# Adding a product's four banks to the residual rows in one VectorE instruction

## What was changed

In all chunks but the last, the two additions of a product, of two banks each, become one instruction over four banks. It waits for both halves of the product and signals `y_added` by two. The last chunk keeps the two additions.

```diff
+            def add_four(m, k):
+                tick = K7 * m + k
+                row, dst = acc_rows(m, k, 0)
+                four = acc[:, row:row + 4, OUT_OF[k][1] * 512:OUT_OF[k][1] * 512 + 512]
+                bank = first_bank(m, k) * 512
+                if m < 2 and k in (0, 3):
+                    for x in range(row, row + 4):
+                        dve.wait_ge(acc_loaded[x], 16)
+                if k in (1, 4):
+                    dve.wait_ge(s["y_added"], 2 * tick)
+                if k == 5:
+                    dve.wait_ge(s["y_added"], 2 * (tick - 2))
+                dve.wait_ge(s["y_ready"], 2 * tick + 2)
+                dve.tensor_tensor(four, heads(c.banks[:, bank:bank + 2048]), four, ALU.add).then_inc(s["y_added"], 2)
+
...
                 if m % 2 and k == 5 and m + 1 < CHUNKS:
                     zs_cut_lo(m // 2 + 1)
+                if m < CHUNKS - 1:
+                    add_four(m, k)
+                    continue
                 add(m, k, 0)
-                if m == CHUNKS - 1 and k == 6:
+                if k == 6:
                     root(0, 8, 12)
                 add(m, k, 1)
```

## The computation

```python
def ffn(h, w_up, w_down):
    return jnp.square(jax.nn.relu(h @ w_up)) @ w_down

xp = xp + ffn(rmsnorm(xp, norm_ffn_g[l]), w_up[l], w_down[l])
y_prompt = rmsnorm(xp, norm_f_g)
```

## Where the time went without the edit

| | us |
|---|---|
| median of 3 runs (2373.47 to 2377.32) | 2376.34 |
| the profiled execution's own time | 2378.51 |
| its span in the profile | 2376.8 |
| PE busy | 2297.5 (97%) |
| DVE busy | 1587.5 (67%) |
| ACT busy | 1003.3 (42%) |
| POOL busy | 779.8 (33%) |
| PE, DVE and POOL busy in 2028 to 2068 (40 us) | 39.90, 37.26, 15.40 |
| PE, DVE and POOL busy in 2068 to 2108 (40 us) | 40.00, 29.24, 17.70 |

### One profiled run, no edit

How to read it: one execution, slowest core, us unless ns; L and a number is a source line. 1 busy time by engine, 2 the same in 40 slices (tenths; PEclk the granted TensorE clock), 3 DMA queues, 4 the chain that set the end, 5 groups by cost and what they waited for, 6 DMA issues and landing times.

```text
span 2376.8 us, 34154 instructions
## 1 busy us (share of the span) xinstructions
PE 2297.5 (97%) x12708; PEld 2100.6 (88%) x12708; DVE 1587.5 (67%) x2317; ACT 1003.3 (42%) x1959; POOL 779.8 (33%) x663
## 2 busy tenths in 40 slices
PE   7999999999899999969999999999999999999995
PEld 5999999999888888769999999999888888888884
DVE  6536564487676666586657644644678877897788
ACT  5333332211344344246667666766622322222233
POOL 4000001000122333254464543343534443434342
PEclk9999999999899999989999999999999999999998
DMA  5022334331655544337654543463452313231303
GB/s 181 27 81 89 103 101 143 118 106 45 221 177 157 152 134 133 120 116 243 191 173 136 179 134 122 133 212 125 158 183 80 98 43 98 82 90 44 98 27 142
DMA packets 304056, 296.72 MB, mean 125 GB/s; under 512 B 41212, under 2 KB 243296, under 8 KB 300556
## 3 DMA queue, kind: packets, MB, share of 16 engines
q1 hardware_dynamic: 303892, 294.54, 39.5%
HBM read 205.15 MB, written 89.44 MB: 124 GB/s over the span
## 4 chain that ended last, share of the span: by engine, by line
PE 50%; DVE 4%; ACT 1%; issue 1%; POOL 1%; DVEq 0%; ACTq 0%; POOLq 0%
PE bank L120 16%; PE bank L121 16%; PE bank L122 16%; DVE f_h_cut L2420 1%; PE bank L2580 1%; DVE f_up_cut L2416 1%; PE bank L2646 1%; PE bank L2648 1%; ACT f_h_cut L2276 1%; DVE f_acc L2491 1%; DVE f_part L2456 0%; DVE f_acc L2482 0%; ACT f_part L2303 0%; DVE xn L2450 0%; DVE xn L2516 0%
## 5 line engine op out<-in xcount | busy, mean ns | idle before, releaser
L120 PE MATMUL bank<-f_h_cut,f_up_cut 128*128 128x344 f32 x1344 | 438.1, 326 | 16.4 <-DVE f_up_cut L2416 6.7
L121 PE MATMUL bank<-f_h_cut,f_up_cut 128*128 128x344 f32 x1344 | 434.0, 323 | 0.0
L122 PE MATMUL bank<-f_h_cut,f_up_cut 128*128 128x344 f32 x1344 | 431.2, 321 | 0.0
L120 PE MATMUL bank<-f_dn_cut,f_z_cut 128*128 128x512 f32 x896 | 349.8, 390 | 3.6 <-ACT f_z L2307 2.8
L121 PE MATMUL bank<-f_dn_cut,f_z_cut 128*128 128x512 f32 x896 | 349.4, 390 | 0.0
L122 PE MATMUL bank<-f_dn_cut,f_z_cut 128*128 128x512 f32 x896 | 349.4, 390 | 0.0
L120 PE MATMUL bank<-h_hi,w_lo 128*128 128x412 f32 (+1 forms) x960 | 337.3, 351 | 0.0
L121 PE MATMUL bank<-h_lo,w_hi 128*128 128x412 f32 (+1 forms) x960 | 336.3, 350 | 0.0
L122 PE MATMUL bank<-h_hi,w_hi 128*128 128x412 f32 (+1 forms) x960 | 336.1, 350 | 0.0
L2482 DVE TENSOR_TENSOR f_acc<-bank,f_acc 128x1024 f32<-128x1024 f32 x224 | 269.1, 1217 | 93.9 <-PE bank L122 93.8
L120 PEld LDWEIGHTS bank<-f_h_cut,f_up_cut 128*128 128x128 f32 x1344 | 255.0, 190 | 20.4 <-DVE f_up_cut L2416 12.8
(11 more groups left out here) (453 smaller groups left out, 4151.9 us busy)
## 6 DMA issues: line engine op xcount, KB each, us to landing
z_dram<-f_z SPq DMA_DIRECT2D x96, 344.0 KB, 2.2
p_dram<-ffn_gains SPq DMA_DIRECT2D x24, 1024.0 KB, 4.6
xn<-z_dram SPq DMA_DIRECT2D x44, 512.0 KB, 3.7
f_dn_raw<-in_w_down_dram SPq DMA_DIRECT2D x32, 512.0 KB, 6.4
up_raw<-in_w_up_dram SPq DMA_DIRECT2D x25, 512.0 KB, 4.1
up_raw<-in_w_in_dram SPq DMA_DIRECT2D x24, 512.0 KB, 5.7
up_raw<-p_dram SPq DMA_DIRECT2D x48, 256.0 KB, 5.2
f_up_raw<-in_w_up_dram SPq DMA_DIRECT2D x24, 512.0 KB, 4.5
```

What stands on the lines that cost most here:

```text
L120: pe.matmul(out, wl, xh, start=start and k == 0, stop=False, skip_group_check=skip)
L121: pe.matmul(out, wh, xl, start=False, stop=False, skip_group_check=skip)
L122: last = pe.matmul(out, wh, xh, start=False, stop=stop and k == n - 1, skip_group_check=skip)
```

## Measured

The kernel now needs 0.81% more time.

| | before | after |
|---|---|---|
| median, us | 2375.43 (4 runs, 2373.47 to 2377.32) | 2395.26 (4 runs, 2394.11 to 2399.84) |
| ratio, 95% interval | | 1.0081 [1.0069, 1.0093] |
| profiled execution's own time | 2378.51 | 2394.76 |
| span in the profile | 2376.8 | 2393.0 |
| DVE busy | 1587.5 | 1585.0 |

The kernel became slower, by 19.8 us of the medians (16.4 to 22.1 by the interval). The two profiled executions lie 16.25 us apart. Four lines of the page of after: the span; the busy times; the down part's first pass, whose idle time stands behind the bar; and the wide addition.

What follows compares the result with a forecast made beforehand. TensorE was taken to bound the down part, full everywhere else and regaining nothing: 7 x 2.2 = 15 us of stalls on 2376 gave 2391 us, range 2380 to 2401; faster 0.04, same 0.11, slower 0.85.

Steps and rivals of the forecast that it cites:

- no slack: Products 4 and 5 of chunks 1, 3, ..., 13, seven places, where VectorE's cuts meet GpSimd's sums; most other products leave over 3 us.
- two delays add up: At those places the whole addition must end, about 1.1 us, and the chain of sums and cuts comes 1.1 us later.
- a stall of 2.2 us: Product 5's addition would end near 2033.6 instead of 2031.35, stalling TensorE 2.2 us at each of seven places, 15 us.
- the prediction's chain: Cuts queue behind wide additions; product 4's dn_cut releases GpSimd's sum 1.1 us later, and all following sums and cuts shift.
- the instruction saved gives back nothing: On VectorE, one instruction of 2048 columns instead of two of 1024 gains no time, as VectorE idles elsewhere.

## Review

### Why the prediction was right, and what it left out

The main cause of the 19.8 us: TensorE waits 2.3 us at one place in each of seven odd chunks for the addition of product 5, whose four banks are now freed at once and late. The profile of the change puts 16.2 us of TensorE's waits down to it; it was 0.2 us before. With only a small cut (that of zs) moved from ahead of that addition to behind it, and all wide additions kept, these waits were gone and the time was 2375.32 us, as before the change.

- *The place.* The prediction said that only the addition of product 5 in chunks 1, 3, ..., 13 has no slack, and that a wide addition in most other products neither costs nor saves. Right: TensorE waited for a wide addition at these seven places alone, and undoing 21 of the 105 (products 2, 3 and 5 of the odd chunks) brought 2377.82 us, a ratio to before of 1.0008 [0.9998, 1.0017], with 84 still wide.
- *The mechanism.* It said that two delays add up: the whole addition must end and not its first half, and the cuts ahead of it come 1.1 us later, because they queue behind wide additions. Right: with product 5's addition alone in two, TensorE's waits for these additions at the seven places fell from 16.2 to 8.7 us; with product 3's alone in two, to 11.1 us. In the trace, GpSimd's last sum ended 1.13 us later than before, counted from the end of product 4.
- *The size of a stall.* 2.2 us were forecast; the gap between two matmuls grew by 2.21 us. Seven of them are 15.5 us, 2391 us as forecast.
- *What was left out.* The measured median is 4 us above that. The step "a stall of 2.2 us" times seven took the stall as the only cost, but in two of seven places the granted clock fell to the lower level behind the stall (0.83 over 10 us), and eight matmuls took 3.4 us instead of 1.8, 3.1 us in all. One profile shows this; how often it happens in the other executions isn't shown, and the mean clocks on record (0.981 to 0.984 after, 0.980 to 0.985 before) don't tell the two kernels apart. So the last 4 us of the medians stay open. In the runs with product 5's or product 3's addition in two, with stalls of 1.2 to 1.6 us, no clock fell behind any of the 14.
- *Which addition holds the cuts back.* In the change as it stands it is product 3's, as the prediction's chain has it: VectorE idled for 0.88 us before that addition, so nothing ahead of it came late, and the cuts of product 4's turn (those that stand ahead of its addition) began as it ended. But undoing it doesn't undo the delay. With the additions of products 3 and 5 in two, seven stalls of 0.5 us and 4.7 us of time were left; they went with product 2's addition in two as well (2377.82 us) and not with product 4's (2380.61 us). The wide addition of product 2 ends later, the two cuts behind it end later, and they push product 3's first narrow addition to product 3's end. That was hidden as long as product 3's wide addition waited for that end anyway. In TensorE's waits, product 5's addition undone alone gives back 7.5 of 16.2 us (8.7 left), product 3's alone 5.1 (11.1 left); both together leave 3.5, and with product 2's as well 0.2, as in the kernel before.
- *Why these cuts are long.* A cut reads two operands from SBUF, and took 1.22 us while GpSimd was idle and 2.77 to 3.42 while it ran its sums; the zs cut took 2.42 us, to the end of GpSimd's last sum, and 0.22 where it came after that sum. The additions, with one operand in PSUM, took 2.28 to 2.29 us also beside a running sum. The Trainium skill, "SBUF — State Buffer", section "Who interferes with whom", states that a VectorE instruction with two SBUF inputs contends with a GpSimd instruction that reads SBUF, that the ports they share are an exclusive lock, and that the order of issue decides who blocks, while a VectorE instruction with at most one SBUF input, outside the modes with two ports, doesn't contend. The trace agrees, with the 2.42 and 0.22 us of the zs cut; no run took GpSimd's sums away to test it.

That the instruction saved gives back nothing was right as well. All additions of banks together took 269.1 us of VectorE before and 257 after (240.3 for the wide ones, about 17 for the last chunk's), but VectorE's busy time fell by 2.5 us only, as cuts of z took longer (120.9 us before, 132.6 after, for those from the tiles `xn` and `ffn_gains`). VectorE idles between its additions, and none of it reached the end.

### What to carry to other kernels

Where another engine waits for an instruction's first half, joining the halves costs that engine the second half's duration wherever the work is late, and the later instructions of the joined engine can start later after their data. Look at the tightest place of the whole pipeline and not at the mean slack: VectorE was busy 67% here, and in 69 of the 105 products the banks were free over 3 us before TensorE came to them, but at seven places it was 0.15 us. When one of several delays is undone, another may show behind it, so undo them together as well as singly. The Trainium skill, "Perfetto Trace Analysis", section "Optimizing Scalar/DVE Operations", says: "If Scalar/Vector aren't saturated, but are causing bubbles on other engines, breaking up instructions may allow work to be completed sooner." This case is its mirror image, and the trace agrees: joining made seven bubbles of 2.3 us. An instruction that nobody waits for soon, as the zs cut, is better put behind the one that is awaited: that alone took the 19.8 us away.

### What the runs showed of the hardware that was not expected

A stall of TensorE of 2.3 us, in a stretch where it was busy throughout before and after, was followed in two of seven places by 3.4 us at the lower clock level, which began 1.2 us (1873.00 to 1874.23) and 1.5 us (2121.92 to 2123.37) after it had gone on working. The other five stalls of the same length were not. Such a stall cost about 1.5 us more than its own length. The kernel before showed the same in its own profile: a wait of 2.8 us at the start of the down part, with shorter waits of 0.3 and 0.4 us ahead of it, was followed by 3.4 us at the lower level. Every variant has that wait, and of the eight profiles four show the fall (one for 6.8 us) and four don't.
